# Eight written-out heads of a product-key search, with the first search round reading the scores in place

**Profiler page.** One profiled execution on the slowest core, in us unless ns is written; L12 is line 12 of the kernel. 1 busy time (PEld: TensorE's weight loads), 2 busy tenths in 40 slices (PEclk: granted clock), 3 DMA queues, 4 the chain that ended last, 5 costly groups with the idle time before them and its releaser, 6 DMA issues.

```text
span 2179.2 us, 29228 instructions
## 1 busy us (share of the span) xinstructions
PE 1806.2 (83%) x8699; PEld 1559.2 (72%) x8699; DVE 1641.1 (75%) x2574; ACT 635.6 (29%) x865; POOL 1297.4 (60%) x684
## 2 busy tenths in 40 slices
PE   1795760699788899998888878979879999999995
PEld 0683650486666788998888878969857777777774
DVE  4879499301663594999978968969439999999998
ACT  1232120123422224332233313323323333333332
POOL 1447569664033134776665546646448888888884
PEclk9798885799889899999999889989989999999998
DMA  7560210221222124776766697797789999999994
GB/s 297 194 244 34 80 55 0 64 94 55 77 68 78 58 87 154 242 257 223 228 209 211 214 294 249 217 322 233 231 278 340 340 334 345 339 338 339 338 337 167
DMA packets 323325, 450.25 MB, mean 207 GB/s; under 512 B 16695, under 2 KB 246327, under 8 KB 320217
## 3 DMA queue, kind: packets, MB, share of 16 engines
q1 hardware_dynamic: 234928, 285.79, 38.8%
q0 software_dynamic: 36864, 134.23, 17.9%
q10 hardware_dynamic: 51498, 29.82, 4.4%
HBM read 397.35 MB, written 52.43 MB: 206 GB/s over the span
## 4 chain that ended last, share of the span: by engine, by line
PE 46%; DVE 22%; issue 16%; POOL 9%; DMA 3%; ACTq 2%; ACT 2%; DVEq 1%; POOLq 0%; SPq 0%
PE ps L824 15%; PE ps L825 14%; PE ps L826 14%; POOL w_lo L451 7%; DVE hot L1348 5%; DVE gathered L1305 3%; DVE hot L1344 2%; ACTq L787 2%; PE ps L969 1%; DVE dots L1309 1%; PE ps L917 1%; PE ps L939 1%; DMA routes_dram<-stage 1%; DMA ada_w<-in_w_ada 1%; DVE cand L1257 1%
## 5 line engine op out<-in xcount | busy, mean ns | idle before, releaser
L480 POOL TENSOR_TENSOR tile_lo<-tile_raw,tile_hi 128x1024 fp32r<-128x1024 f32 x256 | 616.0, 2407 | 292.3 <-ACT tile_hi L732 291.6
L451 POOL TENSOR_TENSOR w_lo<-w_raw,w_hi 128x2048 fp32r<-128x2048 f32 x44 | 350.4, 7967 | 425.8 <-ACT w_hi L607 425.8
L732 ACT ACTIVATE tile_hi<-tile_raw 128x1024 fp32r<-128x1024 f32 x256 | 271.5, 1061 | 803.2 <-PE ps L826 727.5
L824 PE MATMUL ps<-hT_hi,tile_hi 128*128 128x384 f32 x1024 | 361.1, 353 | 61.9 <-POOL tile_lo L480 61.1
L825 PE MATMUL ps<-hT_lo,tile_hi 128*128 128x384 f32 x1024 | 352.5, 344 | 0.0
L826 PE MATMUL ps<-hT_hi,tile_lo 128*128 128x384 f32 x1024 | 351.9, 344 | 0.0
L824 PE MATMUL ps<-tile_hi,wt_hi 128*128 128x512 f32 x768 | 309.0, 402 | 12.7 <-DVE wt_lo L1405 11.9
L1405 DVE TENSOR_TENSOR wt_lo<-weighted,wt_hi 128x384 fp32r<-128x384 f32 x128 | 304.3, 2378 | 12.7 <-ACT wt_hi L799 8.6
L824 PE MATMUL ps<-w_hi,hT_hi 128*128 128x512 f32 x448 | 179.5, 401 | 146.9 <-POOL w_lo L451 132.8
L826 PE MATMUL ps<-tile_hi,wt_lo 128*128 128x512 f32 x768 | 301.1, 392 | 0.0
L825 PE MATMUL ps<-tile_lo,wt_hi 128*128 128x512 f32 x768 | 301.0, 392 | 0.0
(11 more groups left out here) (192 smaller groups left out, 2817.2 us busy)
## 6 DMA issues: line engine op xcount, KB each, us to landing
tile_raw<-in_peer_uT SPq DMA_DIRECT2D x128, 512.0 KB, 4.9
tile_raw<-in_peer_v SPq DMA_DIRECT2D x128, 512.0 KB, 6.6
w_raw<-in_w_in SPq DMA_DIRECT2D x28, 1024.0 KB, 5.2
ada_w<-in_w_ada SPq DMA_DIRECT2D x24, 1024.0 KB, 5.1
acts_dram<-acts SPq DMA_DIRECT2D x128, 192.0 KB, 3.7
routes_dram<-stage ACTq DMA_DIRECT2D x24, 1024.0 KB, 13.0
acts_in<-acts_dram SPq DMA_DIRECT2D x128, 192.0 KB, 5.2
routes_in<-routes_dram SPq DMA_DIRECT2D x128, 192.0 KB, 6.7
```

The costliest lines, as they stand in the source:

```text
L451: pool.tensor_tensor(w_lo[:, half], w_raw[:, half], w_hi[:, half].bitcast(F32), ALU.subtract).then_inc(w_low, 1)
L480: pool.tensor_tensor(by_k(tile_lo[:, raw % 2]), tile_raw[raw], by_k(tile_hi[:, raw % 2].bitcast(F32)), ALU.subtract).then_inc(tile_low, 1)
L732: act.activation(by_k(tile_hi[:, raw % 2]), tile_raw[raw], ACT.Copy).then_inc(tile_high, 1)
L824: pe.matmul(dst, sh, mh, start=start, stop=False)
```

**Old kernel.**

- median of 3 runs: 2191.05 us
- the profiled execution's own time: 2180.96 us
- its span: 2179.2 us
- TensorE (matmul) busy: 1806.2 us, 83%
- VectorE (DVE) busy: 1641.1 us, 75%
- GpSimd (POOL) busy: 1297.4 us, 60%
- ScalarE (ACT) busy: 635.6 us, 29%
- mean granted TensorE clock: 0.919

**Task.**

```python
def block_fn(hb):
    qv = (hb @ w_q).reshape(PEER_BLOCK, PEER_HEADS, PEER_DKEY)
    s1 = jnp.einsum('thd,nd->thn', qv[..., :half], subkeys1)
    s2 = jnp.einsum('thd,nd->thn', qv[..., half:], subkeys2)
    v1, i1 = lax.top_k(s1, PEER_TOPK)
    v2, i2 = lax.top_k(s2, PEER_TOPK)
    cand_s = (v1[..., :, None] + v2[..., None, :]).reshape(PEER_BLOCK, PEER_HEADS, -1)
    cand_i = (i1[..., :, None] * PEER_NKEYS + i2[..., None, :]).reshape(PEER_BLOCK, PEER_HEADS, -1)
    top_s, pos = lax.top_k(cand_s, PEER_TOPK)
    eidx = jnp.take_along_axis(cand_i, pos, axis=-1)
    wts = jax.nn.softmax(top_s.astype(jnp.float32), axis=-1).astype(hb.dtype)
    ug = expert_u[eidx]
    act = jax.nn.gelu(jnp.einsum('thkd,td->thk', ug, hb))
    vg = expert_v[eidx]
    return jnp.einsum('thk,thkd->td', wts * act, vg)
```

**Change tried.** The copy of a head's scores into `work` is gone. The first maximum, its indices and the replacement read the scores themselves, and the replacement writes `work`, which the second round goes on reading. The loop over heads 2 to 7 is written out, so the head's number is known when the program is built.

```diff
             def topk(h):
                 wait_apart(dve, scores_copied, h * 2 + 2, sumsq)
-                st.inc(dve.tensor_copy(work.rearrange("p a b n -> p a (b n)"), scores[:, bass.ds(h * 2, 2), :]))
+
+                def found_in(a, b):
+                    return scores[:, h * 2 + a, b * NKEYS:(b + 1) * NKEYS]
+
+                each(lambda a, b: st.inc(dve.max(vals[:, a, b, 0:8], found_in(a, b))))
                 st.wait_apart()
-                each(lambda a, b: st.inc(dve.max(vals[:, a, b, 0:8], work[:, a, b])))
-                st.wait_apart()
-                each(lambda a, b: st.inc(dve.max_index(idx_u[:, a, b, 0:8], vals[:, a, b, 0:8], work[:, a, b])))
-                each(lambda a, b: st.inc(dve.match_replace(work[:, a, b], vals[:, a, b, 0:8], work[:, a, b], VERY_LOW)))
+                each(lambda a, b: st.inc(dve.max_index(idx_u[:, a, b, 0:8], vals[:, a, b, 0:8], found_in(a, b))))
+                each(lambda a, b: st.inc(dve.match_replace(work[:, a, b], vals[:, a, b, 0:8], found_in(a, b), VERY_LOW)))
                 st.wait_apart()
...
-            TOPK_STEPS = 1 + 5 * 2 * NB + 1 + 5 * NB + 2 + 3 + 2 + 2 + 2
             topk(0)
             topk(1)
             dve.wait_ge(h2_copied, 1)
             for buf in range(2):
                 row_dots(buf, buf, 0)
-            with dve.Fori(2, PEER_HEADS) as h:
-                st.loop(h - 2, TOPK_STEPS + 2)
+            for h in range(2, PEER_HEADS):
                 topk(h)
                 for buf in range(2):
                     row_dots(h * 2 + (buf - 2), buf, h - 1)
-            st.end(PEER_HEADS - 2)
```

**Predicted.** VectorE's search was taken to set the pace between 855 and 1110 us. Copies 6.0, loop's turn 2.5 and dropped waits 0.6 us sum to about 9 us saved, giving 2182 us, in 2172 to 2192.

**Effect.** New time over old: 0.9943, so faster.

The changed kernel takes 2179.43 us (median of 7 runs, 2172.03 to 2182.74) against 2191.05 us before: 0.9943 of it, with a 95% interval of 0.9923 to 0.9963. That is 11.6 us, or 0.57%, faster; the interval spans 8 to 17 us.

The account below looks back on a forecast made before the run.

Parts of the forecast that it names:

- The copies: In VectorE's search of heads 2 to 7, dropping the six copies of the scores saves 6.0 us of busy time.
- what holds the copy up may hold up the next instruction instead: In VectorE's search, part of the gain may be lost: head 7's copy took 2.34 us against a mean of 1.00.
- The loop: Before the six copies, at the loop's turn, about 2.5 us of VectorE's 4.0 us of idle time should go.
- the dropped wait: In each of six heads the next step has one step fewer to wait for: some 0.1 us each, 0.6 in all.
- a plain dependence costs 0.24 us: Wait between dependent VectorE steps, taken from 2.6 us before 11 copies of the dots; used to size the loop's saving.
- VectorE never waits for another engine there: Between 855 and 1110 us VectorE sets the pace; GpSimd waits 27.3 us for heads to be found.
- Heads 0 and 1 gain nothing: After these heads VectorE waits 12.5 us for the first gathers anyway, so only six heads count.
- TensorE has room for the gain, and the stages behind start earlier by as much: TensorE's 17.3 us of waiting behind GpSimd is room for the about 9 us gain, which later stages get in full.
- The rival, stalls of 2 us a head from fetching the new instructions: In the six written-out heads, fetching while gathers and tiles load the DMA gives 2194 us; slower was given 0.07.

Follow-up runs that it names:

- the first three experiments: Heads written out with the copy kept (2184.49 us); the changed kernel with each head's first maxima taken twice (2182.51 us); the kernel before, run again (2188.69 us).

**Why the prediction was near, though its terms were mis-sized.**

The main cause that the runs show is the loop over heads 2 to 7 (the six heads). It cost VectorE 10.3 us of idle time between its own steps while the rest of the kernel waited for its search, and writing the heads out, with nothing else changed, made the kernel 3.7 to 11 us faster (0.9966 of before). Taking the copies away gave about 4.2 us of VectorE's work and, by the timed runs, 5 to 10 us; the traces do not locate what goes beyond 4.2 us.

| VectorE in the six heads, us | kernel before | same, again | written out, copy kept | changed | changed, again | copy in heads 0, 1 | maxima added |
|---|---|---|---|---|---|---|---|
| length | 251.3 | 250.7 | 245.7 | 237.7 | 242.5 | 245.5 | 246.3 |
| busy | 236.4 | 235.8 | 236.6 | 229.05 | 233.4 | 236.3 | 237.3 |
| waits for gathers | 0 | 0 | 4.6 | 4.3 | 4.8 | 4.8 | 4.3 |
| other idle time | 14.9 | 14.9 | 4.6 | 4.35 | 4.35 | 4.5 | 4.6 |
| the search ends at | 1107.3 | 1106.8 | 1101.3 | 1098.2 | 1102.5 | 1101.1 | 1106.6 |

(Other idle time is the length less busy time less gather waits. The search ends where the experts of head 7 are formed.)

- **The copies.** The prediction gave them 6.0 us of busy time. With the heads written out and the copy kept, the six copies took 4.2 us, 0.69 us each. The other 1.8 us had been hold-ups: the copy of head 7 took 2.34 us, and the trace before has a GpSimd subtraction from 1074.72 to 1077.10 us over its start at 1075.32. The prediction warned that what holds the copy up may hold up the next instruction instead. The hold-ups did move, though to later steps. In the changed kernel's first profile the integer shift `pick_u` of head 7 began at 1088.35 us, took 2.27 us instead of about 0.19, and ended at 1090.62 us, just behind a GpSimd subtraction that ran from 1088.11 to 1090.57 us. The Trainium skill says in "SBUF — State Buffer", section "Who interferes with whom", that some VectorE instructions and GpSimd's share one pair of SBUF ports and that whoever comes first keeps it for the whole instruction. The trace agrees: the held shift ended 0.05 us and the held copy 0.56 us behind the end of the subtraction, and the maxima, at 278 to 280 ns on average, were not held in any of the profiles.
- **The loop: the step that was mis-sized.** The prediction gave 2.5 us to the loop's turn and 0.6 us to the dropped wait, on the ground that a plain dependence costs 0.24 us. That figure was itself a cost of the loop. Written out, the same wait before the copy of the dots took 0.13 us and most others 0.03 us. The idle time that the writing out removed was 10.3 us (14.9 to 4.6), spread over every wait of a head and not only at its turn.
- **"VectorE never waits for another engine there"** held before and fell with the change. Once faster, VectorE reaches the dot products of head 2 before the gathers (the rows of experts that the DMA brings for them) have landed, and waits 4.3 to 4.8 us in the six heads in every written-out profile. That gave back nearly half of the loop's gain; the prediction had no such term.
- **Heads 0 and 1 gain nothing:** borne out by the traces, not settled by the times. Before the change VectorE waits behind them 18.6 us for a copy by ScalarE and then the 12.5 us for gathers that the prediction named; the first of these waits takes up the 2.8 us that they save. With the copy put back there alone the kernel took 2178.10 us, between the 2174.70 and 2179.43 us of the changed kernel's two series, but 3.4 us above the one that was timed beside it.
- **TensorE has room for the gain, and the stages behind start earlier by as much:** borne out up to the next stage. From 840 to 1110 us TensorE's idle time fell from 24.3 us to 15.7 and 18.6 us in the two profiles of the changed kernel. In all seven profiles TensorE took up the found pairs 30.6 to 31.6 us behind the end of the search. To the end of the kernel it is less clear: with 9.8 us of maxima added to the changed kernel, the six heads grew by 4 to 9 us and the kernel by 3 to 10 us, and that kernel ended its search no earlier than the kernel before, yet took 0.9973 of its time.
- **The rival, stalls of 2 us a head from fetching the new instructions:** no sign of it. In the written-out heads 4.35 to 4.6 us of idle time is left besides the waits for gathers, less than the 14.9 us of the loop.

The corrected sum is 4.2 us for the copies, 10.3 us for the loop, less 4.6 us for the gathers: 9.9 us, where the prediction had 9. That these agree is luck: the loop was put 7.2 us too low, the copies 1.8 us too high, and the 4.6 us were missed. The sum is one of the six heads alone, which were 8 to 14 us shorter. As head 2 began 4 us later in both profiles of the changed kernel, its search ended only 4.3 to 9.1 us earlier than before.

Measured were 11.6 us and, in a second series, about 16 us (0.9927). What goes beyond the sum is not located. Hold-ups move the six heads by up to 8 us between executions with the same instructions there (237.7 to 245.5 us), the untouched part behind them took 1071 to 1082 us, and the changed kernel's runs also had a higher mean granted clock (last section).

The written-out heads with the copy kept gave 0.9966 (0.9949 to 0.9983) and the whole change 0.9943 (0.9923 to 0.9963) and 0.9927 (0.9908 to 0.9945). So both halves seem to matter, and the intervals do not settle the split more finely than that. The prediction held a gain within 0.5% for more likely (0.53) than one above it (0.40). The first series came out at 0.57%, and its interval leaves both open.

**What to carry to other kernels.**

In a loop over a few long rounds, look at the idle time before every step, not only at the turn: register work of 0.04 to 0.1 us and a second wait stood between dependent steps here, and the idle time that went with the loop was 10.3 us in six rounds. By the traces, a copy is worth its undisturbed time (0.69 us), not its mean in a profile where another engine holds it up (1.00 us), since here the hold-ups passed to other steps. And when the pacing engine is made faster, ask what it will reach too early: here the gathers took back 4.6 us.

**What the runs showed of the hardware that was not expected.**

In the three profiled executions without the copies in heads 0 and 1, head 2 began at 860.0 to 860.5 us; in the four with them it began at 855.5 to 856.1 us. The difference is there before the first changed instruction, at about 749 us. From 720 to 735 us, behind a stretch in which TensorE was mostly idle, its mean granted clock was 0.61, 0.62 and 0.64 of full speed in the former and 0.78 to 0.89 in the latter, so it spent more of that time at 1.2 GHz. Why these should go with a change that comes later, or whether seven executions fell so by chance, stays open.

The time of a run of the kernel before goes with its mean granted clock (a correlation of -0.81 over its 51 later runs). In the 29 runs of the kernel before that were timed beside the first three experiments, the three slowest, 2195.7 to 2199.5 us, had 0.913 and 0.914, and a run of 2180.7 us had 0.921. The two profiled executions of that kernel had 0.919 and 0.921. The 51 runs had 0.913 to 0.921, the 13 runs of the changed kernel 0.919 to 0.924. Whether the higher clock comes from the shorter search or is a gain of its own was not tested.
